# One hybrid layer on eight cores: 720 fp32 products written as three products of rounded pairs, with the weights split on three engines

## The chip, the cores and the metric

The kernel runs on all 8 cores of one Trainium2 chip (two dies of four cores each). The cores do not talk to each other: each makes its own share of the output rows. The metric is device time in microseconds (us) of the slowest core. Engines have short names below: PE is TensorE's matmul side, PEld its weight load, DVE is VectorE, ACT ScalarE, POOL GpSimd, SP SyncE. L743 is line 743 of the profiled kernel.

## The reference

One layer of a streaming encoder in float32, for a prompt of 1024 rows and for 8 streams of 16 new rows each, with shared weights:

```python
h = rmsnorm(x, norm_mix_g)
proj = h @ w_in                      # z | xBC | dt | q | k | v | gate_a | gate_b
...                                  # Mamba-2 scan gives y, stick-breaking attention gives o
branch_a = y.astype(x.dtype) @ w_a
branch_b = o @ w_b
merged = jax.nn.sigmoid(gate_a) * branch_a + jax.nn.sigmoid(gate_b) * branch_b
x = x + merged @ w_out
hf = rmsnorm(x, norm_ffn_g)
x = x + (jax.nn.silu(hf @ w_gate) * (hf @ w_up)) @ w_down
g = jax.nn.sigmoid(rmsnorm(x, norm_ple_g) @ w_ple_gate)
x = x + g * (p.astype(x.dtype) @ w_ple)
```

D_MODEL is 1024, D_FF 2816, PLE_DIM 256. Besides the final norm of x, the outputs are the new K and V rows, convolution rows and scan states.

## The kernel before

**Rows and units.** A core owns 128 prompt rows and 16 sample rows, 144 in all (`OWN`). The scan and the attention need keys, values and states of all 1040 rows (`ROWS`), so those projections are made for all rows on every core; everything else is made for the 144 own rows. Weights come in 87 units through HBM: a unit is 8 k-tiles of 256 columns (1 MB, `w_raw` 128x2048), or for the down projection 11 k-tiles of 128 columns (0.7 MB, 128x1408). The order of units is fixed: 14 prefix units (kinds B, v, x, k) with own-row units C, z and q between them, then ga, gb, wb, wa, wo (4 units each), gate and up in turn (11 each), down (16), emb (1) and pg (4). Three raw slots (`SLOTS`) hold units: unit n+3 is loaded by SP once unit n has been read.

**Two kinds of product.** Prefix units are *split*: ACT writes a rounded copy w_hi of the weights (type fp32r, L1087), DVE subtracts it from the raw weights to get w_lo (L1409), the rows h are kept as h_hi and h_lo, and each k-tile takes three fp32r matmuls: hi x hi, hi x lo and lo x hi (L699, one record each in the trace). The moving operand there has 384, 272 or 256 columns. Own-row units are plain fp32 matmuls on the raw slot (`one_tile`, L743, moving operand 144 columns; `down_part`, L787). A plain fp32 matmul appears in the trace as two records, each with its own weight load.

**Order.** `schedule()` writes one list of events for all engines: a unit's first half (`half`: for an own unit its first tile of 128 output columns) and its second (`block`), with attention steps, norms and loads hung between them. Every engine walks this list and takes its own steps; across engines there are only semaphores. Attention of head group u runs beside the prefix units of group u+1; the last group's runs beside ga and gb.

**After the attention.** wb and wa products are read from their bank by DVE, multiplied with the gates, and added by POOL (`merged`, L1813). wo products are added to x by DVE, which also makes `x_gained` = x times the norm's gain (L1655). gate and up products are scaled by DVE (L1713), gate goes through SiLU on ACT (L1191), POOL multiplies the two (`ffn_act`, L1818), and down adds 22 k-tiles for each pair of output tiles in four units. Results lie in 7 banks in turn. The norm's root and reciprocal (L1278, L1647) are made beside the first gate unit.

Of the kernel before, what the change touches and what calls it, by code (L numbers as in the profile page):

```python
# [26 lines left out]
P = 128  # L27
# [41 lines left out]
SLOTS = 3  # L69
FIRST_BLOCKS = 6  # L70
# [57 lines left out]
SPLIT_UNITS = [n for n, u in enumerate(UNITS) if u.split]  # L128
DOWN_UNITS = [n for n, u in enumerate(UNITS) if u.kind == "down"]
# [31 lines left out]
def schedule():  # L161
# [66 lines left out]
    for kind, what in (("gate", "ffn"), ("pg", "ple")):  # L228
        put(end(kind), ("stat", what))
        before.setdefault(BLOCK_AT[UNIT_AT[kind, 0], 0], []).append(("norm", what))  # L230
# [13 lines left out]
    for ev in out:  # L244
        if ev[0] == "half" and UNITS[ev[1]].kind == "down":
            seq += [("part", n) for n in range(ev[1] - 3, ev[1])]
        seq.append(ev)
    out = []
    for ev in seq:
# [8 lines left out]
        if n is not None and n + SLOTS < len(UNITS):  # L258
            out.append(("load", n + SLOTS))
# [102 lines left out]
def allocate(nc, S, ctx):  # L362
# [15 lines left out]
    S.raw = [sb(f"w_raw{n}", [P, UNIT]) for n in range(SLOTS)]  # L378
    S.w_hi = [sb(f"w_hi{n}", [P, KT, UC + n * NH], F32R) for n in range(2)]
    S.w_lo = [sb(f"w_lo{n}", [P, KT, UC + n * NH], F32R) for n in range(2)]  # L380
    S.h_own = sb("h_own", [P, KT, LEAD + OWN])
    S.v_rows, S.v_s = sb("v_rows", [P, CHUNKS, UC]), sb("v_rows_sample", [TD, UC])

    S.y = sb("y", [P, KT, OWN])
# [4 lines left out]
    S.o = sb("o", [P, KT, OWN])  # L389
# [22 lines left out]
    with ExitStack() as here:  # L412
        S.p_t = sb("p_rows", [P, PLE // P, OWN], at=here)
        S.x = sb("x", [P, KT, OWN], at=here)
        S.sig_a, S.sig_b, S.merged = [sb(n, [P, KT, OWN], at=here) for n in ("sig_a", "sig_b", "merged")]
        S.xg, S.sq, S.act = [sb(n, [P, k, OWN], at=here) for n, k in (("x_gained", KT), ("x_sq", KT), ("ffn_act", FT))]
        S.rstd = [sb(f"rstd{n}", [P, OWN], at=here) for n in range(3)]
        S.gs, S.us, S.sg = [[sb(f"{n}{m}", [P, 2, OWN], at=here) for m in range(2)] for n in ("gate_s", "up_s", "gate_sig")]
        S.emb = sb("embedding", [P, KT, OWN], at=here)
# [24 lines left out]
    with ExitStack() as here:  # L444
        def att(name, shape, dt=F32):
            return sb(name, shape, dt, here)
# [14 lines left out]
    S.raw_in = [sem(f"raw_in{n}") for n in range(SLOTS)]  # L461
# [38 lines left out]

    S.merge_done, S.x_done = count("merge_done", range(4)), count("x_done", LAST_IN_TWO)
# [35 lines left out]
def raw_free(S, n):  # L537
# [4 lines left out]
    if not u.blocks:  # L542
        return S.part_done.at(n)
    return S.done.at((n, u.blocks - 1))
# [48 lines left out]
def sync_program(nc, sp, S, A):  # L593
    def load(n):
        if n >= SLOTS:
            sp.wait_ge(*raw_free(S, n - SLOTS))
        slot = S.raw[n % SLOTS]
        if UNITS[n].kind == "down":
            sp.dma_start(slot[:, 0:DOWN], A["w_down_units"][DOWN_UNITS.index(n)]).then_inc(S.raw_in[n % SLOTS], 16)
        else:  # L600
            m = n if n < DOWN_UNITS[0] else n - len(DOWN_UNITS)
            sp.dma_start(slot[:, :], A["w_units"][m]).then_inc(S.raw_in[n % SLOTS], 16)
# [1323 lines left out]
```

## Time and profile before

| | us |
|---|---|
| median of 2 runs | 790.82 (787.84 and 793.8) |
| the profiled execution, its own time | 791.5 |
| its span on the slowest core (core 5) | 790.0 |
| spans of the other cores | 780.9 to 788.6 |
| PE busy, PEld busy | 745.8, 699.9 |
| DVE, ACT, POOL busy | 310.9, 188.8, 44.8 |
| HBM read | 100.92 MB |

The profile is of one execution. In its rows a matmul's length is from its start to a modelled end in the pipeline, so that neighbours overlap: what a stream of matmuls costs is read from start to start, or from a run's length and count in the chain of work that ended last. A group line gives line, engine, operation, out<-in with shapes, count, then busy us and mean ns of one, then idle time ahead of it and what ended it. The granted clock (PEclk) is a share of TensorE's full 2.4 GHz.

### The profile page before, as it was taken

Reading aid. Unit: us, or ns where it says so; the run is one execution under the profiler, and the core shown is the slowest. Engines: PE = TensorE matmul, PEld = TensorE weight load, DVE = VectorE, ACT = ScalarE, POOL = GpSimd, SP = SyncE. Lnnn points to the kernel's source line nnn. Section 1 sums busy time; section 2 is a strip of 40 time slices with the busy share of each in tenths; the row PEclk is TensorE's granted clock in tenths of the full one; section 3 lists DMA queues with packets and bytes.
Section 4 is the critical chain, followed back from the end, with each engine's and each line's share of the span. In section 5 each row is a group of like instructions: output and inputs, shape, how many; then the busy total and the mean of one; then the engine's idle time right before and its main releaser. Section 6 shows DMA issues by size and latency. Waiting matters only on the chain.

```text
span 790.0 us, 14508 instructions; the slowest of 8 cores (780.9 to 790.0 us)
## 1 busy us (share of the span) xinstructions
PE 745.8 (94%) x5505; PEld 699.9 (89%) x5505; DVE 310.9 (39%) x587; ACT 188.8 (24%) x327; POOL 44.8 (6%) x86
## 2 busy tenths in 40 slices
PE   2979999989999989999999999999999999998996
PEld 2979998979998879789879988998899999998985
DVE  3545757575757542741371064015201211110015
ACT  4654232222141222422322132114100110000013
POOL 0000011010201100000000000000001110100000
PEclk9999999999999999999999999999999999999998
DMA  8872131210240114304012110306477777776881
GB/s 233 272 217 67 54 107 54 82 53 2 81 126 36 40 42 138 107 1 161 16 54 108 54 42 28 108 7 211 157 245 259 263 270 270 268 257 220 242 275 74
DMA packets 21650, 104.72 MB, mean 133 GB/s; under 512 B 2560, under 2 KB 6592, under 8 KB 12624
## 3 DMA queue, kind: packets, MB, share of 16 engines
q1 hardware_dynamic: 21584, 103.80, 39.5%
q8 instruction: 47, 0.77, 0.4%
q14 instruction: 19, 0.16, 0.1%
HBM read 100.92 MB, written 2.87 MB: 131 GB/s over the span
## 4 chain that ended last, share of the span: by engine, by line
PE 84%; DMA 5%; DVE 4%; issue 3%; ACT 2%; DVEq 0%; SPq 0%; POOL 0%; ACTq 0%; POOLq 0%
PE bank L699 37%; PE bank L743 28%; PE bank L787 3%; DMA w_raw<-w_units 2%; DMA w_raw<-w_down_units 2%; PE bank L988 2%; PE bank L953 2%; PE bank L1006 2%; PE bank L891 2%; PE bank L1014 1%; PE bank L882 1%; DMA x_by_row<-x_rows 1%; ACT L1242 1%; PE bank L905 1%; PE bank L970 0%
## 5 line engine op out<-in xcount | busy, mean ns | idle before, releaser
L699 PE MATMUL bank<-h_hi,w_hi 128*128 128x384 f32 (+1 forms) x480 | 164.8, 343 | 15.0 <-DVE w_lo L1400 15.0
L699 PE MATMUL bank<-h_lo,w_hi 128*128 128x384 f32 (+1 forms) x480 | 155.8, 325 | 0.0
L699 PE MATMUL bank<-h_hi,w_lo 128*128 128x384 f32 (+1 forms) x480 | 155.2, 323 | 0.0
L699 PEld LDWEIGHTS bank<-h_hi,w_hi 128*128 128x128 f32 x480 | 91.7, 191 | 23.3 <-issue 22.0
L743 PE MATMUL bank<-x_gained,w_raw 128*128 128x144 f32 x832 | 102.7, 286 | 0.5 <-DMA w_raw<-w_units 0.5
L743 PEld LDWEIGHTS bank<-x_gained,w_raw 128*128 128x128 f32 x832 | 102.2, 190 | 0.7 <-issue 0.7
L699 PEld LDWEIGHTS bank<-h_lo,w_hi 128*128 128x128 f32 x480 | 91.9, 191 | 0.6
L699 PEld LDWEIGHTS bank<-h_hi,w_lo 128*128 128x128 f32 x480 | 91.6, 191 | 0.0
L699 PE MATMUL bank<-w_hi,h_hi 128*128 128x256 f32 (+3 forms) x288 | 83.0, 288 | 0.0
L699 PE MATMUL bank<-w_lo,h_hi 128*128 128x256 f32 (+3 forms) x288 | 82.2, 286 | 0.0
L699 PE MATMUL bank<-w_hi,h_lo 128*128 128x256 f32 (+3 forms) x288 | 81.7, 284 | 0.0
L743 PE MATMUL bank<-h_own,w_raw 128*128 128x144 f32 (+1 forms) x576 | 80.0, 298 | 0.0
L1622 DVE TENSOR_TENSOR_SCAN left<-keep,left 128x512 f32<-128x512 f32 x32 | 41.0, 1281 | 95.8 <-ACT keep L1260 95.7
L743 PEld LDWEIGHTS bank<-h_own,w_raw 128*128 128x128 f32 x576 | 76.0, 198 | 2.9 <-issue 2.4
L699 PEld LDWEIGHTS bank<-w_lo,h_hi 128*128 128x128 f32 (+1 forms) x288 | 52.5, 182 | 0.8
L699 PEld LDWEIGHTS bank<-w_hi,h_hi 128*128 128x128 f32 (+1 forms) x288 | 52.4, 182 | 0.8
L699 PEld LDWEIGHTS bank<-w_hi,h_lo 128*128 128x128 f32 (+1 forms) x288 | 52.3, 182 | 0.7
L787 PE MATMUL bank<-ffn_act,w_raw 128*128 128x144 f32 x352 | 44.6, 287 | 2.8 <-DMA w_raw<-w_down_units 2.5
L787 PEld LDWEIGHTS bank<-ffn_act,w_raw 128*128 128x128 f32 x352 | 43.6, 190 | 3.7 <-issue 3.7
L1272 ACT ACTIVATE weights_t<-bank 128x512 f32<-128x512 f32 (+1 forms) x36 | 20.7, 574 | 66.7 <-PE bank L988 66.4
L1409 DVE TENSOR_TENSOR w_lo<-w_raw,w_hi 128x2048 fp32r<-128x2048 f32 x13 | 29.7, 2286 | 12.6 <-ACT w_hi L1087 12.6
L1460 DVE SCALAR_TENSOR_TENSOR conv_x<-xbc_raw,vectors_sb,conv_x 128x1043 f32<-128x1043 f32 x24 | 31.2, 1302 | 1.5
(227 smaller groups left out, 806.8 us busy)
## 6 DMA issues: line engine op xcount, KB each, us to landing
w_raw<-w_units SPq DMA_DIRECT2D x70, 1024.0 KB, 5.4
w_raw<-w_down_units SPq DMA_DIRECT2D x16, 704.0 KB, 5.3
x_by_row<-x_rows SPq DMA_DIRECT2D x8, 512.0 KB, 6.4
x_in<-x_t SPq DMA_DIRECT2D x4, 768.0 KB, 13.0
k_cache<-k_cache_t SPq DMA_DIRECT2D x4, 512.0 KB, 4.1
v_cache_sb<-v_cache SPq DMA_DIRECT2D x4, 512.0 KB, 5.0
x_in<-x_t SPq DMA_DIRECT2D x2, 544.0 KB, 16.3
w_raw<-w_units SPq DMA_DIRECT2D x2, 512.0 KB, 11.9
```

Source lines behind the costliest of these rows:

```text
L699: last = pe.matmul(out, lhs, rhs, start=(start and m == 0), stop=(stop and m == len(pairs) - 1))
L743: last = pe.matmul(out, raw_tiles(n)[:, k, t * P:(t + 1) * P], rhs(k), start=(k == 0), stop=(k == KT - 1))
L787: last = pe.matmul(out, w[:, k, :], S.act[:, f, :], start=(f == 0), stop=(f == FT - 1))
L882: last = pe.transpose(out[0:m, q * P:(q + 1) * P], S.cx[(2 * g + q) % 3][:, chunk_cols(c)], S.ident)
L891: pe.matmul(S.st[:, 0:HC], S.b_rows[:, c, :], S.dxe[c % 2][:, :], start=(c == 0), stop=(c == CHUNKS - 2))\
L953: last = pe.matmul(S.zb[i][:, :], q[half, pair, 0:P], k[half, pair, keys_], start=True, stop=(part == 0))
L988: last = pe.transpose(out[:, c * P:c * P + m], w[0:m, c * P:(c + 1) * P], S.tables[0:m, 0:m])
L1006: last = pe.matmul(S.ob[64 * i:64 * i + 64, pair * P:(pair + 1) * P], S.v_rows[:, 4 * part + c, (h + i) * HD:(h + i + 1) * HD], w_t[i][:, ...
L1272: last = act.activation(w_t[:, :, 0:m], S.att_tp[:, :].rearrange("p (c m) -> p c m", c=4)[:, :, 0:m], ACT.Copy)
L1409: dve.tensor_tensor(lo, raw, hi.bitcast(F32), ALU.subtract).then_inc(S.lo_done.sem, 1)
L1460: return dve.scalar_tensor_tensor(out, src[:, t:t + n], w, out, ALU.mult, ALU.add)
L1622: dve.tensor_tensor_scan(rev(left, c0, c0 + w), rev(keep, 0, w), rev(keep, 0, w), left[:, c0 + w:c0 + w + 1], ALU.mult, ALU.bypass).then_i ...
```

## The change

720 fp32 matmuls, those of wb, wa, wo, gate, up and down (50 units), become three fp32r matmuls each, as in the prefix. For each of these units ACT writes the rounded weights into one of three high buffers (`own_hi`), DVE subtracts them from the raw weights for 6 of 8 k-tiles (8 of 11 in down), and POOL for the rest (`own_lo`); the low part is written over the raw weights in the slot. The operands are split too: o, y, x_gained by ACT and DVE, merged and ffn_act by ACT and POOL. From ga on there are six slots instead of three (`DEEP`). Unit 0 of each kind takes k-tiles 0 to 5 of both output tiles in its first half, and 6 and 7 in its second. ga, gb, emb and pg keep plain fp32.

```diff
+DEEP = 6
+BY_DVE = 6 * UC
+DOWN_BY_DVE = 8 * P
+HIGHS = 3
+OWN_SPLIT_KINDS = ("wb", "wa", "wo", "gate", "up", "down")
...
+def around_own(events):
+    last_wo = UNIT_AT["wo", 3]
+    out = []
+    for ev in events:
+        ends = ev[0] == "part" or ev[0] == "block" and ev[2] == UNITS[ev[1]].blocks - 1
+        n = ev[1] if ends else None
+        hi = [("own_hi", n + HIGHS)] if ends and n + HIGHS in OWN_SPLITS else []
+        lo = [("own_lo", n + 2, h) for h in range(2)] if ends and n + 2 in OWN_SPLITS and n + 2 != last_wo + 3 else []
+        if n == last_wo:
+            out += [ev, lo[0], ("x_lo", 3), lo[1]] + hi
+        else:
+            out += hi + [ev] + lo
...
 def tensor_program(nc, pe, S):
+    def split_tile(n, t, x_hi, x_lo, ks=range(KT), ready=None):
+        out = acc_of(S, n, 0)[:, t * OWN:(t + 1) * OWN]
+        hi = S.high[OWN_SPLITS.index(n) % HIGHS][:, :].rearrange("p (k c) -> p k c", k=KT)
+        lo = S.low[SLOT_OF[n]][:, 0:UNIT].rearrange("p (k c) -> p k c", k=KT)
+        cols = slice(t * P, (t + 1) * P)
+        for k in ks:
+            if k == 0 or k * UC == BY_DVE:
+                pe.wait_ge(*S.own_lo_done[k > 0].at(n))
+            if ready and k % 2 == 0:
+                pe.wait_ge(*ready(k // 2))
+            for m, (w, x) in enumerate(((hi, x_hi), (hi, x_lo), (lo, x_hi))):
+                last = pe.matmul(out, w[:, k, cols], x(k), start=(t == 0 and k == 0 and m == 0), stop=(k == KT - 1 and m == 2),
+                                 skip_group_check=True)
+        return last
+    def split_product(n, part, x_hi, x_lo, ready=None):
+        if UNITS[n].i:
+            return split_tile(n, part, x_hi, x_lo, ready=ready)
+        for t in range(2):
+            last = split_tile(n, t, x_hi, x_lo, (range(6), range(6, KT))[part], ready)
+        return last
...
-            last = pe.matmul(out, w[:, k, :], S.act[:, f, :], start=(f == 0), stop=(f == FT - 1))
+            if k == 0 or k * P == DOWN_BY_DVE:
+                pe.wait_ge(*S.own_lo_done[k > 0].at(n))
+            for m, (w, x) in enumerate(((hi, S.act_hi), (hi, S.act_lo), (lo, S.act_hi))):
+                last = pe.matmul(out, w[:, k, :], x[:, f, :], start=(f == 0 and m == 0), stop=(f == FT - 1 and m == 2))
...
+    def own_high(n):
+        m = n - HIGHS
+        act.wait_ge(*raw_arrived(S, n))
+        act.wait_ge(*unit_done(S, m if m in OWN_SPLITS else DEEP_FROM - 1))
+        size = DOWN if UNITS[n].kind == "down" else UNIT
+        act.activation(S.high[OWN_SPLITS.index(n) % HIGHS][:, 0:size], S.raw[SLOT_OF[n]][:, 0:size], ACT.Copy)\
+           .then_inc(S.own_hi_done.sem, 1)
...
+    def own_low(n, h):
+        if h:
+            return
+        dve.wait_ge(*S.own_hi_done.at(n))
+        cols = slice(0, DOWN_BY_DVE if UNITS[n].kind == "down" else BY_DVE)
+        dve.tensor_tensor(S.low[SLOT_OF[n]][:, cols], S.raw[SLOT_OF[n]][:, cols], S.high[OWN_SPLITS.index(n) % HIGHS][:, cols].bitcast(F32), ALU.subtract)\
+           .then_inc(S.own_lo_done[0].sem, 1)
...
+            pool.wait_ge(*S.merged_hi.at(m))
+            pool.tensor_tensor(S.m_lo[:, pair, :], v, S.m_hi[:, pair, :].bitcast(F32), ALU.subtract).then_inc(S.merged_lo.sem, 1)
...
+    def own_low(n, h):
+        if h == 0:
+            return
+        pool.wait_ge(*S.own_hi_done.at(n))
+        cols = slice(DOWN_BY_DVE, DOWN) if UNITS[n].kind == "down" else slice(BY_DVE, UNIT)
+        pool.tensor_tensor(S.low[SLOT_OF[n]][:, cols], S.raw[SLOT_OF[n]][:, cols],
+                           S.high[OWN_SPLITS.index(n) % HIGHS][:, cols].bitcast(F32), ALU.subtract).then_inc(S.own_lo_done[1].sem, 1)
```

On PE, the start of wo stands so before (merged is the moving operand, one row per fp32 matmul, tile 0 then tile 1):

```order
L743 MATMUL bank<-merged,w_raw 128x144 [waits read_by_dve,raw_in1,merge_done]
L743 MATMUL bank<-merged,w_raw 128x144
L743 MATMUL bank<-merged,w_raw 128x144 [waits merge_done]
L743 MATMUL bank<-merged,w_raw 128x144
L743 MATMUL bank<-merged,w_raw 128x144 [waits merge_done]
L743 MATMUL bank<-merged,w_raw 128x144
L743 MATMUL bank<-merged,w_raw 128x144 [waits merge_done]
```

and so now, on PE at the same place (w_high_last is a high buffer, w_lo a slot with the low part):

```order
L838 MATMUL bank<-merged_hi,w_high_last 128x144 [waits read_by_dve,own_w_lo_by_dve,merged_lo_done]
L838 MATMUL bank<-merged_lo,w_high_last 128x144
L838 MATMUL bank<-merged_hi,w_lo 128x144
L838 MATMUL bank<-merged_hi,w_high_last 128x144
L838 MATMUL bank<-merged_lo,w_high_last 128x144
L838 MATMUL bank<-merged_hi,w_lo 128x144
L838 MATMUL bank<-merged_hi,w_high_last 128x144 [waits merged_lo_done]
```

Each row of before has become three; the stationary operand changes with every third row only, and the moving operand stays 144 columns wide.

On ACT, between the last gb block and the first gate's root, before:

```order
L1150 ACTIVATE sig_b<-bank 128x288 [waits products_done] x2
L1157 ACTIVATE x_sq<-x 128x288 [waits read_by_dve] x4
L1278 ACTIVATE rstd<-bank,eps 128x144 [waits stat_done]
L1191 ACTIVATE gate_s<-gate_s 128x288 [waits read_by_dve] x2
L1191 ACTIVATE gate_s<-gate_s 128x288 [waits act_done,read_by_dve] x9
```

and now, on ACT from wa's third unit to wo's first:

```order
L1277 ACTIVATE merged_hi<-merged 128x288 [waits merge_done]
L1271 ACTIVATE w_hi<-w_raw 128x2048 [waits raw_in0,products_done]
L1277 ACTIVATE merged_hi<-merged 128x288 [waits merge_done]
L1271 ACTIVATE w_high_last<-w_raw 128x2048 [waits raw_in1,products_done]
L1286 ACTIVATE x_gained_hi<-x,vectors_sb 128x144 [waits read_by_dve]
L1286 ACTIVATE x_gained_hi<-x,vectors_sb 128x144
L1298 ACTIVATE x_sq<-x 128x288 [waits read_by_dve]
```

Ahead of each unit's own step ACT now has a weight copy of 2048 elements, which waits for that unit's products; the last merged_hi, which wo waits for, stands behind such a copy.

## Rows read from the trace of the kernel before

**Rows 1.** The page's first part: busy us, share of the span, instructions.
```profile
PE 745.8 (94%) x5505; PEld 699.9 (89%) x5505; DVE 310.9 (39%) x587; ACT 188.8 (24%) x327; POOL 44.8 (6%) x86
```

**Rows 2.** The chain that ended last, in time: start us, length us, what, count.
```profile
569.70 38.87 PE bank L743 x304
...
628.97 82.32 PE bank L743 x672
```

**Rows 3.** Groups by form, PE, 560 to 790 us.
```profile
L743 PE MATMUL bank<-x_gained,w_raw 128*128 128x144 f32 x832 | 102.7, 286 | 0.5 <-DMA w_raw<-w_units 0.5
...
L787 PE MATMUL bank<-ffn_act,w_raw 128*128 128x144 f32 x352 | 44.6, 287 | 2.8 <-DMA w_raw<-w_down_units 2.5
L743 PE MATMUL bank<-merged,w_raw 128*128 128x144 f32 x128 | 16.1, 287 | 0.2 <-POOL merged L1813 0.2
...
L699 PE MATMUL bank<-p_rows,w_raw 128*128 128x144 f32 x32 | 4.2, 288 | 0.6 <-DMA w_raw<-w_units 0.6
```

**Rows 4.** Timeline of rounded matmuls on PE, 256 moving columns: start us, length us.
```profile
378.27 0.28 PE L699 MATMUL bank<-w_hi,h_hi 128*128 128x256 f32 x1
...
379.21 0.27 PE L699 MATMUL bank<-w_hi,h_lo 128*128 128x256 f32 x1
379.32 0.28 PE L699 MATMUL bank<-w_hi,h_hi 128*16 128x256 f32 x1
...
379.90 0.28 PE L699 MATMUL bank<-w_hi,h_lo 128*16 128x256 f32 x1
```

**Rows 5.** The same with 384 and with 272 moving columns.
```profile
382.64 0.34 PE L699 MATMUL bank<-h_hi,w_hi 128*128 128x384 f32 x1
...
383.88 0.34 PE L699 MATMUL bank<-h_lo,w_hi 128*128 128x384 f32 x1
...
394.24 0.28 PE L699 MATMUL bank<-h_hi,w_lo 128*128 128x272 f32 x1
...
395.36 0.29 PE L699 MATMUL bank<-h_hi,w_lo 128*128 128x272 f32 x1
```

**Rows 6.** Groups by form, PEld: loads of rounded operands, 128 and 16 columns.
```profile
L699 PEld LDWEIGHTS bank<-h_lo,w_hi 128*128 128x128 f32 x480 | 91.9, 191 | 0.6
...
L699 PEld LDWEIGHTS bank<-w_hi,h_hi 128*16 128x16 f32 x32 | 3.0, 94 | 0.7
```

**Rows 7.** Timeline of L1014: weight loads of 128 columns, matmuls with 32.
```profile
355.88 0.97 PEld L1014 LDWEIGHTS bank<-weights_t,v_cache_sb 128*128 128x128 f32 x8
...
355.88 1.08 PE L1014 MATMUL bank<-weights_t,v_cache_sb 128*128 128x32 f32 x8
```

**Rows 8.** Groups by form: copies and subtractions on ACT, DVE, POOL.
```profile
L1409 DVE TENSOR_TENSOR w_lo<-w_raw,w_hi 128x2048 fp32r<-128x2048 f32 x13 | 29.7, 2286 | 12.6 <-ACT w_hi L1087 12.6
L1087 ACT ACTIVATE w_hi<-w_raw 128x2048 fp32r<-128x2048 f32 x13 | 24.8, 1911 | 7.5 <-DMA w_raw<-w_units 5.3 <-PE bank L699 2.2
...
L1818 POOL TENSOR_TENSOR ffn_act<-gate_s,up_s 128x288 f32<-128x288 f32 x11 | 8.8, 803 | 76.9 <-DVE up_s L1713 69.4 <-ACT gate_s L1191 7.4
L1713 DVE TENSOR_TENSOR gate_s<-bank,rstd 128x288 f32<-128x288 f32 x11 | 5.0, 458 | 34.4 <-PE bank L743 34.3 <-DVE rstd L1647 0.2
...
L1797 POOL TENSOR_TENSOR x_sq<-x_sq 128x144 f32<-128x144 f32 x8 | 3.9, 488 | 57.3 <-ACT x_sq L1157 57.3
...
L1400 DVE TENSOR_TENSOR w_lo<-w_raw,w_hi 128x1024 fp32r<-128x1024 f32 x2 | 2.5, 1226 | 1.9 <-ACT w_hi L1076 1.9
```

**Rows 9.** Windows: us, PE, PEld, DVE, ACT, POOL busy, PEclk, DMA share, GB/s.
```profile
565.90:569.30 3.40, 3.40 (x29) 3.13 (x27) 0.00 (x0) 0.00 (x0) 0.00 (x0) 1.00 0.72 292
569.30:572.70 3.40, 3.40 (x16) 3.40 (x16) 0.71 (x3) 0.00 (x0) 0.00 (x0) 0.50 0.00 0
572.70:576.10 3.40, 3.40 (x30) 3.40 (x29) 0.00 (x0) 0.41 (x1) 0.00 (x0) 1.00 0.37 77
...
610.00:711.00 101.00, 100.75 (x823) 100.73 (x822) 14.50 (x34) 9.59 (x18) 11.57 (x18) 1.00 0.76 265
```

More of the change, by code:

```diff
@@ L229, in schedule @@
         put(end(kind), ("stat", what))
-        before.setdefault(BLOCK_AT[UNIT_AT[kind, 0], 0], []).append(("norm", what))
+        first = before.setdefault(BLOCK_AT[UNIT_AT[kind, 0], 0], [])
+        if kind == "gate":
+            first += [("own_lo", UNIT_AT[kind, 0] + 2, h) for h in range(2)]
+        first.append(("norm", what))
+    first = start("ga")
+    for g in range(NG):
+        put(first + 1 + 2 * g, ("y_hi", g))
+        put(first + 2 + 2 * g, ("y_lo", g))
+        put(first + (4 + 3 * g if g < 3 else NE + 3), ("o_hi", g))
+        put(first + (5 + 3 * g if g < 3 else NE + 4), ("o_lo", g))
     out = []
@@ L257, in schedule @@
             n = ev[1]
-        if n is not None and n + SLOTS < len(UNITS):
-            out.append(("load", n + SLOTS))
+        if n is not None:
+            out += [("load", m) for m in NEXT_LOADS[n] if m < DEEP_FROM + SLOTS or not UNITS[n].split]
+        if ev[0] == "block" and ev[1:] == (DEEP_FROM - 1, UNITS[DEEP_FROM - 1].blocks - 1):
+            out += [("load", m) for m in NEXT_LOADS[DEEP_FROM - 1] if m >= DEEP_FROM + SLOTS]
+    return out
+def around_own(events):
[10 more added lines that the diff above has]
+            out += hi + [ev] + lo
+        if ends and UNITS[n].kind == "wo" and n != last_wo:
+            out.append(("x_lo", UNITS[n].i))
+        if ends and UNITS[n].kind == "up":
+            out.append(("act_split", UNITS[n].i))
     return out
@@ L444, in allocate @@
     with ExitStack() as here:
+        S.act_hi, S.act_lo = [sb(n, [P, FT, OWN], F32R, here) for n in ("ffn_act_hi", "ffn_act_lo")]
+        S.gs, S.us = [[sb(f"{n}{m}", [P, 2, OWN], at=here) for m in range(2)] for n in ("gate_s", "up_s")]
+        S.emb = sb("embedding", [P, KT, OWN], at=here)
+    with ExitStack() as here:
         def att(name, shape, dt=F32):
@@ L516, in raw_arrived, with unit_done @@
 def raw_arrived(S, n):
-    return S.raw_in[n % SLOTS], 16 * (n // SLOTS + (n % SLOTS != 0))
+    return S.raw_in[SLOT_OF[n]], 16 * sum(SLOT_OF[m] == SLOT_OF[n] for m in range(1, n + 1))
+def unit_done(S, n):
+    return S.done.at((n, UNITS[n].blocks - 1)) if UNITS[n].blocks else S.part_done.at(n)
 def first_part(j):
@@ L1150, in read_sigmoid, with high_of, step, x_high @@
         act.activation(out[:, 2 * i:2 * i + 2, :], own_block(n), ACT.Sigmoid).then_inc(S.read_a.sem, 1)
+    def own_high(n):
[5 more added lines that the diff above has]
+           .then_inc(S.own_hi_done.sem, 1)
+    def high_of(out, src, ready, done):
+        def step(i):
+            act.wait_ge(*ready(i))
+            act.activation(out[:, 2 * i:2 * i + 2, :], src[:, 2 * i:2 * i + 2, :], ACT.Copy).then_inc(done.sem, 1)
+        return step
+    y_high = high_of(S.y_hi, S.y, S.y_done.at, S.y_hi_done)
+    o_high = high_of(S.o_hi, S.o, S.o_done.at, S.o_hi_done)
+    merged_high = high_of(S.m_hi, S.merged, S.merge_done.at, S.merged_hi)
+    def x_high(i):
+        for k in (2 * i, 2 * i + 1):
+            ins = act.activation(S.xg_hi[:, k, :], S.x[:, k, :], ACT.Copy, scale=S.vec[:, VEC["ffn"]][:, k:k + 1])
+        ins.then_inc(S.x_hi_done.sem, 1)
+    def act_high(m):
+        act.wait_ge(*S.act_made.at(m))
+        act.activation(S.act_hi[:, 2 * m:2 * m + 2, :], S.gs[m % 2][:, :, :], ACT.Copy).then_inc(S.act_hi_done.sem, 1)
     def squares(what, i, ready):
```

135 lines of the change are left out of this document (97 added, 38 removed).

## The prediction

> **What bounds the kernel now.** I read the page's busy line first: PE is busy for 745.8 of 790.0 us, its weight loads for 699.9 [rows 1]. Any change to PE's work before the tail is paid almost in full. Then the chain of waits, from 560 us on. It is one line of PE: 672 records of L743 in 82.32 us, 122.5 ns each, with no other engine between [rows 2]. (The 304 records before them average 127.9 ns; a stretch of half clock lies in them [rows 9].) A plain fp32 matmul is two such records, 245 ns. Last the groups by form, for what the change touches and for what PE waits for there: DMA ends 2.5, 0.6 and 0.5 us of idle time, POOL 0.2 us [rows 3]. So the changed stages are bound by PE alone, and DMA is at a share of 0.76 beside them [rows 9].
>
> **What is removed.** Of the 832 x_gained records 128 belong to pg and stay; 704 go. With 352 of ffn_act and 128 each of merged, o and y [rows 3] (o and y have rows like that of merged) that is 1440 records, the 720 fp32 matmuls: 1440 x 122.5 ns = 176.4 us.
>
> **What is added on PE.** 720 x 3 = 2160 rounded matmuls, each with 144 moving columns and its own load of 128 weight columns. That hi is used twice running saves no load: L699 has 480 loads for the second product too [rows 6]. No rounded matmul of before moves 144 columns, so the spacing t has to be bounded, and there are two laws to choose from.
>
> *By the moving columns.* From start to start 256 columns take (379.21 - 378.27)/8 = 117.5 ns, and with only 16 weight columns to load (379.90 - 379.32)/5 = 116 ns [rows 4]: at that width the load is hidden. 384 columns take 1.24/7 = 177 ns, 272 take 1.12/9 = 124 ns [rows 5]. The slope (177 - 117.5)/128 = 0.465 ns a column leads to 117.5 - 112 x 0.465 = 65 ns at 144 columns.
>
> *By the weight load.* The law above holds only while the load is the shorter. The load of 128 rounded columns lasts 191 ns, that of 16 lasts 94 ns [rows 6]: 97 ns for 112 columns, 0.87 ns each, so 128 columns take the load path for 111 ns, and the other 80 ns are latency, which can overlap. The nearest row with short matmuls is L1014, with 128 weight columns and only 32 moving ones: 8 loads in 0.97 us, the last lasting 0.19, are (0.97 - 0.19)/7 = 111 ns apart, and the 8 matmuls, with a last one of 0.28, 114 ns [rows 7]. Those are halves of plain fp32 matmuls, but their loads are as long as the rounded ones. 32 columns would stream in a small part of that time, so it is the load that sets the pace. 144 moving columns (65 ns) are also fewer than the load allows.
>
> I take t = 112 ns, since two independent readings meet there: 2160 x 112 = 241.9 us. The term is +65.5 us. The Trainium skill, "TensorE: Matmul & The Clock Gate", section "LDWEIGHTS (loading the stationary operand)", puts a load at the number of columns divided by 1.2 GHz, 107 ns here, by which the sum would end 11 us lower. Bounds for t: below, 106 ns, the slope if the latency is read 5 ns higher (230.0 us); above, 124 ns, the pace of the 272-column rounded stream, in case rounded pairs carry some overhead that L1014 does not show (267.8 us).
>
> **Waits removed.** PE's 3.6 us for DMA (2.5 + 0.6 + 0.5) [rows 3] go. A unit of 1 MB had 32 x 122.5 ns = 3.9 us; now it has 48 x 112 = 5.4 us, and three more slots run ahead. -3.6 us.
>
> **Work added on the other engines, per unit of 5.4 us.** ACT: copy 1.91 us [rows 8]. DVE: 1536 elements at (2286 - 1226)/1024 = 1.035 ns each more than the 1024 ones, 1.76 us, and its 0.46 us read of the bank [rows 8]. POOL: (803 - 488)/144 = 2.19 ns an element [rows 8], so 512 elements take 803 + 224 x 2.19 = 1.29 us, and for every second unit two steps of 0.80 us. All are under half of the unit, and stand up to three units ahead: own_hi of unit n+3 starts when n is done, its low parts are made after n+1, and PE wants them after n+2. In down a unit is 33 x 112 = 3.7 us, with 1408 elements to copy (1.91 x 1408/2048 = 1.3 us), and 1.23 us on DVE: still hidden. I cost this at nothing; the cover is some 3 us a unit. Without it, PE would wait for POOL or ACT at the border of each unit.
>
> **The seams.** Where the next product needs the last one's result, a longer chain replaces a shorter one. Before, wo began 0.2 us late. Now, after wa's last matmul, ACT's weight copy stands ahead of merged_hi: 1.91 + 0.44 for merged_hi (as DVE's 0.46) + POOL's 0.80 and some 0.2 us of handing over = 3.4 us. It is wanted only after k-tiles 0 to 5 of both tiles, 36 x 112 = 4.0 us: hidden, barely. At wo to gate DVE's own_low (1.76 us) stands ahead of x_lo: 0.46 + 1.76 + 0.6 + 0.3 = 3.1 us against the same 4.0. At the attention's end own_hi of wb stands ahead of the last weights_t on ACT: about 2.7 us where one half unit (2.0 us) covers it. I put +1.0 us for the three together; between -0.2 and +4.
>
> **The sum**, against the profiled execution's 791.5 us: +65.5 - 3.6 + 1.0 = +62.9, so 854.4 us. That execution is 0.7 us over the median of the two runs (790.8), too little to correct. I say 854.
>
> **Rivals.**
>
> *A. The weight loads hide, and the moving columns rule: faster.* Rounded loads might overlap more deeply than those of plain fp32; they do already start every 117 ns while lasting 191. Then t nears 65 ns: 2160 x 65 = 140.4, a term of -36.0, and 791.5 - 36.0 - 3.6 + 1.0 = 753 us. DMA would allow it: 34 units of 1.05 MB and 16 of 0.72 are 47.2 MB, at 265/0.76 = 349 GB/s [rows 9] 135 us. The change gains below t = (176.4 + 2.6)/2160 = 83 ns. Against it: the load time per column in [rows 6] is of rounded loads themselves, and in L1014, where nothing else is long enough to set the pace, 128-column loads are 111 ns apart [rows 7]. Between the two laws, t from 75 to 90 ns would leave 775 to 807 us, no change. "TensorE: Matmul & The Clock Gate" of the Trainium skill, section "Back-to-back issue gap", gives about 81 ns per matmul for sustained pairs of load and matmul at 128 columns, by which this would be 2160 x 81 = 175.0, a term of -1.4, and 787 us. I give A 0.08: 0.03 under 775 us and 0.05 between.
>
> *B. The clock falls.* After a 3.4 us stretch with L1014's load-paced matmuls the granted clock was 0.50 for 3.4 us, and PE started 16 records where the next stretch has 30 [rows 9]: 1.2 GHz instead of 2.4, and some 1.6 us lost. The new stream is load-paced for 240 us, though with 65/112 of its time streaming, more than L1014's. A dozen such falls would be +19 us, 873; a clock that stays low doubles the load too: 2160 x 224 = 484 us, 1096. For it: the falls come right after the thinnest streams. Against: long stretches with some idle time kept 1.00. 0.03 for more than the range holds.
>
> *C. A wait at unit borders.* PE waits for a POOL or ACT step at each of the 50 units, if two-input subtractions on DVE and POOL slow each other, or the copies come late. The price is at least 1 us for each unit, 50 us, 904; it decides once ACT, DVE or POOL needs over 5.4 us a unit. They need under 2.7. 0.04.
>
> *D. The products don't change.* The order of PE's rows has three rounded rows for one, so this is out.
>
> **Chances.** Load-paced with t from 106 to 124 ns: 0.85. Its own ends: 791.5 + 230.0 - 176.4 - 3.6 + 0.5 = 842 and 791.5 + 267.8 - 176.4 - 3.6 + 4 = 883; two or three short falls of the clock bring the upper one to 885. The range is 842 to 885, and leaves out A, B and C, 0.15, and a little of the main case. Over or under 2% (775 and 807), about what a measurement of this kernel can tell from no change: slower 0.85 + 0.03 + 0.04 and A's slow end (none) = 0.92, less 0.02 for a t just under 90 ns that I haven't thought of: 0.90. Same 0.07, faster 0.03.
>
> **What would show it.** The groups of PE at the new lines with 144 columns should have 2160 matmuls, and the chain should give 112 ns a piece where before it was 122.5; wb to down should take some 242 us. Loads on PEld should start every 111 ns, with PEld busy without a gap, while DVE, ACT and POOL are idle for more than half of it. PE's waits for w_raw DMA should be gone, and the DMA share nearer 0.55 than 0.76. If the pieces are 65 to 90 ns, A holds and the load law is wrong; if they are 112 with PEclk below 0.9 in the stretch, B plays in; if PE's waits name own_hi, own_lo, L1277 or L1987 for more than 4 us, the seams or C were sized wrong.

## The result and the profile after

The changed kernel takes **849.62 us** (median of 11 runs, 848.01 to 867.59); the kernel before 789.94 (10 runs). The ratio is 1.0751, 95% interval 1.0731 to 1.0772: slower by 7.5%. The forecast was 854. Medians are of all executions; ratios leave out those in which the cores of one die ran longer at a lower clock, such as 867.59 and 889.34 us.

The profiled execution took 848.56 us, with spans from 842.5 to 847.0 us and clocks from 0.986 to 0.992; the slowest core is core 2. The page's first part, to be set against [rows 1]:

```profile
PE 806.1 (95%) x6225; PEld 761.9 (90%) x6225; DVE 396.1 (47%) x645; ACT 285.4 (34%) x408; POOL 148.8 (18%) x151
```

PE gained 60.3 us of busy time in a span 57.0 us longer, and 720 instructions (2160 for 1440). POOL tripled, and is still idle for most of the span. The chain that ended last (start us, length us, what, count), against [rows 2]:

```profile
574.83 42.85 PE bank L838 x384
...
618.44 2.19 POOL merged L1985
...
620.71 0.46 ACT merged_hi L1277
...
645.50 112.51 PE bank L838 x1008
758.01 58.96 PE bank L900 x528
```

wb and wa take 42.85/384 = 111.6 ns a matmul, gate and up 112.51/1008 = 111.6, down 58.96/528 = 111.7. Between them the chain leaves PE once, at the seam from wa to wo. One piece of PE's timeline, from start to start:

```profile
645.40 0.28 PE L838 MATMUL bank<-x_gained_lo,w_hi 128*128 128x144 f32 x1
645.52 0.27 PE L838 MATMUL bank<-x_gained_hi,w_lo 128*128 128x144 f32 x1
645.63 0.28 PE L838 MATMUL bank<-x_gained_hi,w_hi 128*128 128x144 f32 x1
...
646.86 0.27 PE L838 MATMUL bank<-x_gained_hi,w_lo 128*128 128x144 f32 x1
```

That is 13 steps in 1.46 us, 112 ns each, and a third product (other weights, w_lo) stands at the same distance as the second, which repeats w_hi. PE's waits from 540 us on (who waits and for whom: us in total, times, longest) are the two that follow; the first is in the tail, where the last norm's squares are summed, and was there before:

```profile
PE bank L1136 <- ACT x_sq L1309: 1.2, 1, 1.2
PE bank L838 <- POOL merged_lo L1987: 0.6, 1, 0.6
```

No wait for a weight transfer is left. Groups by form, core 2, 540 to 860 us (busy, mean ns | idle time before):

```profile
L838 PEld LDWEIGHTS bank<-x_gained_lo,w_hi 128*128 128x128 f32 x240 | 46.1, 192 | 0.0
...
L1271 ACT ACTIVATE w_hi<-w_raw 128x2048 fp32r<-128x2048 f32 x17 | 32.5, 1915 | 39.0 <-PE bank L838 38.9
...
L1992 POOL TENSOR_TENSOR gate_s<-gate_s,up_s 128x288 f32<-128x288 f32 x11 | 23.6, 2143 | 57.2 <-DVE up_s L1884 57.2
...
L2006 POOL TENSOR_TENSOR ffn_act_lo<-gate_s,ffn_act_hi 128x288 fp32r<-128x288 f32 x11 | 8.8, 798 | 0.0
...
L1794 DVE TENSOR_TENSOR w_lo<-w_raw,w_high_last 128x1536 fp32r<-128x1536 f32 x6 | 12.1, 2015 | 0.3 <-ACT w_high_last L1271 0.3
...
L1794 DVE TENSOR_TENSOR w_lo<-w_raw,w_hi 128x1536 fp32r<-128x1536 f32 x6 | 10.5, 1751 | 0.2 <-DVE x L1878 0.2
```

ACT's copies, and most subtractions, cost what [rows 8] let expect. Some of DVE's subtractions of the same size take longer (2015 for 1751 ns). The largest change is L1992, POOL's multiplication of 288 elements, which is the L1818 of [rows 8] under a new line number: 2143 ns for 803. POOL's subtraction of the same size that follows it still takes 798. Windows of gate and up and of down (PE, PEld, DVE, ACT, POOL busy, PEclk, DMA share, GB/s), as [rows 9]:

```profile
645.50:757.50 112.00, 112.00 (x1005) 112.00 (x1005) 45.88 (x43) 50.26 (x45) 56.04 (x41) 1.00 0.54 184
758.00:816.00 58.00, 58.00 (x522) 58.00 (x521) 23.77 (x25) 20.78 (x18) 30.73 (x22) 1.00 0.65 216
```

PE and PEld have no gap, the granted clock is 1.00 (2.4 GHz), and the DMA share fell from 0.76 to 0.54. A stream of matmuls whose spacing is set by their weight loads, as the next section shows it of this one, is called load-paced below.

### The profile page after: what moved, and what is told of

The parts are those of the page before. It is cut to its first block, busy times and chain, and to the rows that moved or that the text cites. A ratio compares the mean times of both kernels' runs of the same rounds, so it can differ in the third digit from the quotient of the medians.

```text
span 847.0 us, 16642 instructions; the slowest of 8 cores (842.5 to 847.0 us)
## 1 busy us (share of the span) xinstructions
PE 806.1 (95%) x6225; PEld 761.9 (90%) x6225; DVE 396.1 (47%) x645; ACT 285.4 (34%) x408; POOL 148.8 (18%) x151
## 4 chain that ended last, share of the span: by engine, by line
PE 88%; DVE 4%; issue 3%; ACT 2%; DMA 2%; POOL 0%; DVEq 0%; SPq 0%; ACTq 0%; POOLq 0%
PE bank L779 35%; PE bank L838 21%; PE bank L823 11%; PE bank L900 7%; PE bank L1101 2%; PE bank L1066 2%; PE bank L1119 2%; PE bank L1004 1%; DMA w_raw<-w_units 1%; PE bank L1127 1%; PE bank L995 1%; DMA x_by_row<-x_rows 1%; ACT L1387 1%; PE bank L1018 0%; PE bank L1083 0%
## 5 line engine op out<-in xcount | busy, mean ns | idle before, releaser
L823 PE MATMUL bank<-h_own,w_raw 128*128 128x144 f32 (+1 forms) x544 | 75.1, 297 | 0.0
L823 PEld LDWEIGHTS bank<-h_own,w_raw 128*128 128x128 f32 x544 | 71.6, 198 | 2.9 <-issue 2.4
L2000 POOL TENSOR_TENSOR w_low<-w_raw,w_hi 128x512 fp32r<-128x512 f32 (+1 forms) x17 | 23.3, 1370 | 259.7 <-ACT w_hi L1271 259.3
L838 PE MATMUL bank<-x_gained_lo,w_hi 128*128 128x144 f32 x240 | 66.3, 276 | 0.0
L838 PE MATMUL bank<-x_gained_hi,w_hi 128*128 128x144 f32 x240 | 65.8, 274 | 0.0
L1271 ACT ACTIVATE w_hi<-w_raw 128x2048 fp32r<-128x2048 f32 (+1 forms) x26 | 45.0, 1730 | 60.1 <-PE bank L838 45.7
L838 PEld LDWEIGHTS bank<-x_gained_hi,w_hi 128*128 128x128 f32 x240 | 46.1, 192 | 0.0
L838 PEld LDWEIGHTS bank<-x_gained_lo,w_hi 128*128 128x128 f32 x240 | 46.1, 192 | 0.0
L838 PE MATMUL bank<-x_gained_hi,w_low 128*128 128x144 f32 x160 | 44.0, 275 | 0.0
```

The costliest lines, as they stand in the source:

```text
L823: last = pe.matmul(out, raw_tiles(n)[:, k, t * P:(t + 1) * P], rhs(k), start=(k == 0), stop=(k == KT - 1))
L838: last = pe.matmul(out, w[:, k, cols], x(k), start=(t == 0 and k == 0 and m == 0), stop=(k == KT - 1 and m == 2), skip_group_check=True)
L1271: act.activation(S.high[OWN_SPLITS.index(n) % HIGHS][:, 0:size], S.raw[SLOT_OF[n]][:, 0:size], ACT.Copy)\
L2000: pool.tensor_tensor(S.low[SLOT_OF[n]][:, cols], S.raw[SLOT_OF[n]][:, cols], S.high[OWN_SPLITS.index(n) % HIGHS][:, cols].bitcast(F32), AL ...
```

## The experiments

They ran in three groups on three chips, each beside the kernel before on the same chip. The first four met a chip on which the kernel before took 814.17 us, its cores at mean clocks of 0.93 to 0.96. Their totals are not set against 849.6; spacings at clock 1.00 can be read in them as elsewhere. The four of the next group (six slots for the first time, all on DVE, half on POOL, four slots) come without a ratio, as the kernel before gave only one time to compare with there, 790.54 us; beside the last four it took 789.7.

### What sets the pace of 112 ns: moving columns halved

```diff
-for m, (w, x) in ...: last = pe.matmul(out, w[:, k, cols], x(k), ...)
+for m, (w, x) in ...: last = pe.matmul(out[:, 0:72], w[:, k, cols], x(k)[:, 0:72], ...)
```

> The changed kernel, but every one of the 2160 rounded matmuls moves only the first 72 of its 144 columns (half of each product is left out); the loads of 128 weight columns, the splits and the transfers stay. Load-paced (my theory): the start-to-start time stays 112 ns and the kernel takes 849 us, unless the clock falls: the stream now fills only some 33 of 112 ns, as thin as ahead of the falls beside L1014, and each 3.4 us at half clock would cost 1.5 to 2 us. Rival, streaming plus a fixed overhead for each rounded pair (65 + 47 ns): 79 ns, so 2160 x 33 = 71 us less, 778 us. Rival, a fixed issue pace for each pair: 112 ns, 849 us.

Measured: 1071.07 us, ratio 1.3146 (1.3110 to 1.3183). The pace kept to the load law, the total to none of the theories. The timeline of core 7, at wb's first matmuls and later in gate:

```profile
575.77 0.29 PE L838 MATMUL bank<-o_hi,w_hi 128*128 128x72 f32 x1
...
576.34 0.28 PE L838 MATMUL bank<-o_hi,w_low 128*128 128x72 f32 x1
...
699.89 0.41 PE L838 MATMUL bank<-x_gained_hi,w_low 128*128 128x72 f32 x1
...
701.38 0.41 PE L838 MATMUL bank<-x_gained_hi,w_hi 128*128 128x72 f32 x1
```

and its window (columns as above):

```profile
600.00:900.00 300.00, 300.00 (x1408) 300.00 (x1408) 67.01 (x67) 71.27 (x67) 78.84 (x61) 0.50 0.28 99
```

At full clock five steps take 0.57 us, 114 ns (the steps of all cores before the clock fell have a median of 112), with half the moving columns. So columns don't set the pace. Then, 573 to 581 us into the span, right as wb began, the granted clock of every core went to 0.50 (1.2 GHz) and stayed there for 454 to 461 us, until the load-paced stages were over: seven steps in 1.49 us, 213 ns. This opened a second question, for later runs.

### Weight columns halved

```diff
-cols = slice(t * P, (t + 1) * P)
+cols = slice(t * P, t * P + 64)        # results in out[0:64, :]
```

> The changed kernel, but each rounded matmul loads only 64 of its 128 weight columns and makes 64 of 128 output rows (the other half is left out); 144 columns still move. Load-paced: the load takes 64 x 0.87 = 56 ns, so the 65 to 67 ns of the moving columns set the pace, and 2160 x 45 ns = 97 us go: 753 us if nothing else comes late; a gate or up unit then lasts 3.2 us, near what its transfer (1 MB) and POOL's steps for a pair of units (about 5.9 of 6.4 us) need, so up to 785 us with waits of PE, but 65 to 70 ns within a tile. Fixed issue pace or streaming plus overhead: 112 ns and 849 us.

Measured: 789.71 us, ratio to the kernel before on this chip 0.9685 (0.9653 to 0.9718). The timeline of core 6:

```profile
650.28 0.23 PE L838 MATMUL bank<-x_gained_hi,w_low 128*64 128x144 f32 x1
...
651.48 0.23 PE L838 MATMUL bank<-x_gained_hi,w_low 128*64 128x144 f32 x1
```

The two rows are 18 steps apart, 67 ns each; the law of the moving columns gave 65. With 64 weight columns the load is short enough for the columns to show, and a pace of 112 ns that belongs to each pair of load and matmul, whatever its columns, is out. Over gate and up the pace was 75 ns, and from wb to emb 82: PE now waited 17.8 us in all from 570 to 760 us (among them for POOL's w_low 5.7 us in 3 waits in wb to up, and for merged_lo 3.7 in 2). That is rival C, alive as soon as a unit takes 3.6 us. The time is 5 us over the upper figure expected, which had allowed for such waits. These waits, of up to 3.2 us, were followed by falls of the clock to 0.50 that ended by themselves after 3.4 us.

### Two products instead of three

```diff
-for m, (w, x) in enumerate(((hi, x_hi), (hi, x_lo), (lo, x_hi))):
+for m, (w, x) in enumerate(((hi, x_hi), (lo, x_hi))):
```

> The changed kernel without the second product of each three (hi x lo of the rows is left out), so 1440 rounded matmuls instead of 2160, and the stationary operand now changes with each one. Load paid by each matmul (my theory): 720 x 111.7 ns = 80 us less, 769 us. Rival, a repeated stationary operand is cheaper (its load is kept, so that the second product cost only its 65 ns and the others more): 47 us less, 802 us.

Measured: 901.95 us, ratio 1.1069 (1.1034 to 1.1105), where 769 was expected. Before the clock fell, the spacing was 112 ns, though now every matmul changes its weights: the repeated w_hi of the full version saves nothing. The chain of core 7 shows where the rest went:

```profile
594.70 2.19 POOL merged L1985
...
598.32 2.79 POOL w_low L2000
...
601.24 38.86 PE bank L838 x181
```

PE waited 2.4 us for POOL's w_low, and from then on it ran at 38.86/181 = 215 ns. On all eight cores the clock fell during this wait or within 2 us of its end, between 594 and 601 us, and stayed at 0.50 for 266 to 270 us. The number of matmuls was right and the step that priced each of them at full clock was wrong.

### One wide product for two k-tiles

```diff
+pe.matmul(wide_out, hi[:, k, cols], x_hi(pair of k-tiles), ...)   # 288 moving columns
+pe.matmul(out, lo[:, k, cols], x_hi(k), ...)                       # 144
```

> The changed kernel with the first two products of each three put into one matmul that loads the high weights once and moves 288 columns (two neighbouring k-tiles of the rows' high part, so the sums are not the layer's and the rows' low part is left out), then low weights by 144 columns. It prices a form in which hi and lo rows lie side by side. Load-paced with the moving columns deciding above 240: 288 columns take 117.5 + 32 x 0.465 = 132 ns, with 112 ns for the low product 244 ns for each k-tile instead of 335: 720 x 91 = 66 us less, 784 us. Rival, a fixed overhead on each matmul (65 + 47): 134 + 47 = 181 and 112, 293 ns: 30 us less, 819 us.

Measured: 803.40 us, ratio 0.9858 (0.9831 to 0.9885). The timeline of core 6:

```profile
649.75 0.34 PE L837 MATMUL bank<-x_gained_hi,w_hi 128*128 128x288 f32 x1
649.93 0.23 PE L839 MATMUL bank<-x_gained_hi,w_low_last 128*128 128x144 f32 x1
...
651.47 0.34 PE L837 MATMUL bank<-x_gained_hi,w_hi 128*128 128x288 f32 x1
```

Seven pairs take 1.72 us, 245 ns a k-tile, as expected (244): 177 from the wide matmul's start, and 67 from the narrow one's. So the narrow matmul's load lies under the wide one's columns, and the matmul of 144 columns again costs 67 ns. The total is 19 us over the 784 expected. Part of that is waits:

```profile
PE bank L837 <- POOL w_lo L2001: 2.3, 1, 2.3
...
PE bank L837 <- POOL merged_lo L1988: 1.2, 1, 1.2
```

They come to 9.4 us on this core. After them the clock fell here too, on seven cores, but for 3.4 us at a time (once 6.8), and it came back within the same stream: with waits as long as that of the version with two products, on the same chip, it is the stream that follows which differs. Two loads and 432 columns thus cost about what a plain fp32 matmul does (245 ns). That form is what x_hi and x_lo side by side as one moving operand would have. By these prices it would tie with fp32 and gain nothing; it was not run.

### The kernel before, with six slots

Plain fp32 stays; only `DEEP = 6` and its slot table go into the kernel before.

> The kernel before, plain fp32 throughout, with only one part of the change: six slots from ga on, with the same order of loads. If the 4 to 5 us that PE lost in the down stage and before emb (182.1 us from wb to emb where 1440 x 122.5 = 176.4) were lost to loads that started too late, they go: 785 us, 0.993 of before. If the transfers were slow and not late, nothing changes: 790 us.

Measured: 784.0 us (782.67 the fastest). Its section from the first down matmul to emb is 43.1 us on every core, 352 x 122.5; in the kernel before it is 46.7 to 49.4. Since this is the best version seen, it was timed again:

> Plain fp32 throughout with six slots from ga on, once more, for an interval against undisturbed runs of the kernel before: 784 us, 0.992 to 0.994 of it, from the down stage, which took 43.1 us on every core in its first run and 46.7 to 49.4 us before.

Measured: **784.68 us, ratio 0.9935 (0.9910 to 0.9960)**. It beats the kernel before by 0.65% and the changed one by 7.6%. Its chain (core 0):

```profile
708.91 43.12 PE bank L801 x352
```

and its waits of PE from 560 us on:

```profile
PE bank L1037 <- ACT x_sq L1182: 1.2, 1, 1.2
PE bank L757 <- POOL merged L1827: 0.2, 1, 0.2
```

From wb to emb it takes 177.3 us, as against 182.1 on core 5 of the kernel before; emb itself takes 3.9 as against 4.7. The waits for weights in the kernel before thus cost 5.6 us on that core. The waits for DMA in three of the rows of [rows 3] come to 3.6.

### The subtractions: all on DVE

```diff
-BY_DVE = 6 * UC
-DOWN_BY_DVE = 8 * P
+BY_DVE = 8 * UC                        # and POOL's own_low returns at once
+DOWN_BY_DVE = 11 * P
```

> The changed kernel with all low parts of the weights made by VectorE (8 of 8 k-tiles, 11 of 11 in down) and none by GpSimd. If the split of the subtraction is hidden, as I costed it: 849 us within 1 us; VectorE needs 2.3 + 0.5 of 5.4 us a unit. If GpSimd's part had been what PE waits for: up to 5 us less. If VectorE comes late at the seams (own_low of 2.3 us ahead of x_lo): 1 to 2 us more.

Measured: 1027.22 us, where 849 to 851 was expected. The cores of one execution part: four have spans of 842 to 860 us at clocks of 0.955 to 0.990, four of 1020 to 1035 at 0.79 to 0.81. All eight waited 1.1 us at the seam from wa to wo. The chain there on core 3:

```profile
617.48 2.73 POOL merged L1985
...
620.88 0.80 POOL merged_lo L1987
...
621.81 18.38 PE bank L838 x86
```

POOL's addition takes 2.73 us in the chain (2.71 by its own duration) beside DVE's subtraction of 2048 elements. After the wait PE runs at 18.38/86 = 214 ns: on cores 1, 3, 4 and 5 the clock fell at 621 to 636 us and stayed at 0.50 for 372 to 376 us.

### The subtractions: half on POOL

```diff
+BY_DVE = 4 * UC
+DOWN_BY_DVE = 6 * P
```

> The changed kernel with GpSimd subtracting half of each unit's low part (1024 of 2048 elements, 640 of 1408 in down) instead of a quarter. GpSimd then needs for a gate and up pair 2 x 2.4 + 2.1 + 0.8 = 7.7 of 10.7 us: still hidden, 849 us, perhaps 1 us more at the seams. If two-input work on VectorE and GpSimd slow each other so much that a quarter was already near the limit, PE waits in each unit and the kernel takes 855 us or more.

Measured: 851.83 us; four of the six executions took 848.85 to 852.38, the other two 897.7 and 962.79. In the profiled one, of 851.27 us, wo takes 22.9 us for 22.2, down 59.6 for 59.0, the longest wait of PE is 0.4 to 0.6 us by core (POOL's w_low), and no clock fell from wb to down. The split between the two engines is nearly free in this direction.

### Four slots

```diff
-DEEP = 6
+DEEP = 4
```

> The changed kernel with four slots instead of six from ga on. A unit now lasts 5.4 us and its transfer about 5.5 us from issue to landing, so one slot beyond the three in work should do: 849 us. If the six slots are what removed PE's waits for DMA, some of those come back: 2 to 5 us more.

Measured: 852.90 us. In the profiled execution, of 855.76 us, wb to down takes what it takes in the changed kernel to within 0.4 us on six cores. On core 0 it takes 0.9 us more, with a wait of 0.6 us in down. On core 7 PE waited 1.0 us for POOL's w_lo in down (`L900`), at the end of a chain that goes back to the landing of a unit of down weights at 800.7 us; the clock fell at 806 us and stayed at 0.50 for 20.5 us, into emb (20.00 us for 93 matmuls). That core has the longest span, 854.2 us. How much of the 3.3 us over the changed kernel the missing slots cost is open, since cores 0 to 3 also had a clock of 0.81 in pg (825 to 838 us).

### Is it DVE's subtraction that slows POOL's addition?

In the changed kernel POOL's `merged` took 2.19 us, [rows 8] has 0.80 for 288 elements. Here DVE's subtraction for wo's second unit waits until merged_lo is done:

```diff
+if n == UNIT_AT["wo", 1]:
+    dve.wait_ge(*S.merged_lo.at(3))
```

> The changed kernel, with one wait more on VectorE: its subtraction for wo's second unit starts only when merged_lo of the last wa unit is done, so it no longer runs beside GpSimd's addition of merged. If GpSimd took 2.19 us there instead of 0.79 because VectorE read two operands at the same time (my theory): the addition is back at 0.8 us, PE's wait of 0.6 us at the start of wo goes, and the kernel takes 849 us, 0.6 us less. Rival, ACT's weight copy ahead of merged_hi sets the seam, or GpSimd is slow for another reason: 2.19 us and the wait stay.

Measured: 1025.82 us, ratio 1.2998 (1.2958 to 1.3037); about 849 was expected. The part on POOL is clear (one tile's instructions by form, core 3, 600 to 640 us; shortest, median, longest):

```profile
L1987 POOL TENSOR_TENSOR merged<-merged,x_gained x3: 802/2180/2182, 601.0 to 611.8; 128x288 f32<-128x288 f32 x3
```

Two additions run beside a subtraction of DVE and take 2.18 us; the last, with DVE held back, takes 0.80. PE's wait for merged_lo went, and the following took its place (core 5):

```profile
PE bank L838 <- DVE w_low_last L1796: 1.0, 1, 1.0
```

The delayed subtraction itself came late, and it was slow in its turn: DVE's operation took 2.74 us instead of 1.75, as one of POOL's had begun just before it. The timelines of core 2 of the changed kernel, and of core 5 here:

```profile
618.21 1.75 DVE L1794 TENSOR_TENSOR w_low_last<-w_raw_last,w_hi 128x1536 fp32r<-128x1536 f32 x1
618.44 2.18 POOL L1985 TENSOR_TENSOR merged<-merged,x_gained 128x288 f32<-128x288 f32 x1 [0.47 <-DVE x_gained L1875]
...
620.43 1.27 POOL L2002 TENSOR_TENSOR w_low_last<-w_raw_last,w_hi 128x512 fp32r<-128x512 f32 x1
620.58 2.74 DVE L1796 TENSOR_TENSOR w_low_last<-w_raw_last,w_hi 128x1536 fp32r<-128x1536 f32 x1 [2.75 <-POOL merged_lo L1989]
```

In both pairs the operation that starts first keeps its time, and the second lasts longer by nearly as much as the two overlap: 1.38 of 1.52 us, and 0.99 of 1.12. On cores 0, 1, 2, 5 and 6 the clock fell at 618 to 627 us, for 369 to 372 us. So the cause of the 2.19 us is shown, and it is also shown that the lost time doesn't depend on which engine keeps PE waiting.

### One unit, or all but one

Only wo's second unit is subtracted wholly by DVE, which lengthens the one operation beside POOL's addition; then the other way round, all units but this one.

```diff
+ALL_BY_DVE = [n for n in OWN_SPLITS if n == UNIT_AT["wo", 1]]
```

> The changed kernel, with one unit of 50, wo's second, subtracted wholly by VectorE (2.3 us instead of 1.8), which makes GpSimd's addition beside it longer and PE's wait for merged_lo 1.1 us instead of 0.6, as in the run with all units by VectorE. If that one wait is what lets the clock fall (my theory): the clock falls near 620 us on some cores and stays at 0.50 until the down stage has ended, those cores need 1020 us and the kernel with them; cores without it 843 us. Rival, the load on VectorE through the whole stage is the cause: no fall, 850 us.

```diff
+ALL_BY_DVE = [n for n in OWN_SPLITS if n != UNIT_AT["wo", 1]]
```

> The other way round: 49 units subtracted wholly by VectorE, and only wo's second shared with GpSimd as in the changed kernel, so that PE's wait at the start of wo is 0.6 us again. Theory: no lasting fall of the clock, 849 us. Rival (VectorE's load through the stage): some cores at half clock for some 370 us, 1020 to 1035 us as with all units.

Measured: one unit 1027.57 us, ratio 1.2995 (1.2947 to 1.3043); all but one 850.08, ratio 1.0761 (1.0733 to 1.0789). With one unit, PE waits 1.1 us for merged_lo on all cores, and four fall:

```profile
core 2: 845.6 us, clock 0.990
core 3: 1023.6 us, clock 0.806
```

Windows of core 3, at the fall, in down, and in the plain fp32 of pg:

```profile
620.40:623.80 3.40, 2.32 (x21) 2.31 (x21) 0.47 (x2) 0.69 (x2) 0.79 (x1) 0.99 0.35 142
623.80:627.20 3.40, 3.40 (x18) 3.40 (x18) 2.40 (x3) 2.21 (x4) 0.85 (x2) 0.50 0.68 207
...
880.00:985.00 105.00, 105.00 (x494) 105.00 (x494) 21.93 (x24) 19.66 (x18) 29.37 (x22) 0.50 0.35 116
997.00:1010.00 13.00, 13.00 (x108) 13.00 (x108) 4.96 (x12) 4.17 (x6) 0.00 (x0) 1.00 0.00 1
```

The first holds the wait (PE busy 2.32 of 3.40 us), the second is full again, but at 0.50. For 372 us the clock does not return, though PE and PEld have no gap in the windows read; it does in the plain fp32 matmuls that follow, in emb. A full-clock core (core 2) does 450 matmuls in 50 us, this one 494 in 105, 213 ns each. With all but one, the wait is 0.6 us and no core falls. So 49 longer subtractions cost nothing that shows, and the fiftieth costs some 178 us (1027.57 less 849.6 or 850.1). The waits and lasting falls of all versions with three products of 144 columns and 128 weight columns, by their profiled executions:

| version | longest wait of PE in the stage | cores at 0.50, for how long |
|---|---|---|
| half on POOL | 0.6 us | none |
| the change | 0.6 us | none |
| all but one by DVE | 0.6 us | none |
| four slots | 1.0 us on one core, late in down | that one, 20.5 us |
| DVE held back | 1.0 us | 5, 369 to 372 us |
| all by DVE | 1.1 us | 4, 372 to 376 us |
| one unit by DVE | 1.1 us | 4, 372 to 376 us |

The other executions, by the spans of their cores, show the same: with one unit by DVE 4 or 5 cores of 8 took over 1015 us, with DVE held back 5 to 8, with all by DVE 3 to 7, and not the same ones each time; no core did in 11 executions of the change and 4 of all but one by DVE. And the length of the wait is not enough by itself: the kernel before had two waits of 1.0 us in down on core 5, among plain fp32 matmuls, and its clock stayed at 1.00 there. What makes one core fall and its neighbour with the same wait not is open. So is whether the moving columns per load count: with 72 the clock fell without such a wait, but on the chip where the kernel before had the lower mean clock, and 72 columns were not run on another.

## Why the prediction came out near, and which terms missed

Against the profiled execution the sum said 854.4, and it is 848.56, 5.8 less. By parts, on the slowest cores:

| part | forecast | measured | difference |
|---|---|---|---|
| new stages, wb to down, seams and all | 242.9 | 242.2 | -0.7 |
| old stages and waits for weights | 180.0 | 182.1 + 0.7 = 182.8 | -2.8 |
| start of wb | as before, 577.0 | 574.6 | -2.4 |
| the rest | 0 | +0.1 | +0.1 |

**The pace** held: 111.7 ns from start to start, the mean over all cores, for 112; 2160 of them make 241.3 us. The rows that carried it were those of loads [rows 6] and the 32-column matmuls of L1014 [rows 7]. What was there an inference from the nearest rows is now shown by two experiments: half the moving columns leave 112 ns, half the weight columns give 67. The rule of 107 ns a load ("TensorE: Matmul & The Clock Gate" in the Trainium skill, section "LDWEIGHTS (loading the stationary operand)") is 5 ns under the measured pace. The 81 ns that the Trainium skill gives on the same page, section "Back-to-back issue gap", and that led to 787 us in rival A, are not borne out: 111.7 with 128 weight columns of this type. A slip in the range: 2160 x 106 ns are 229.0 us and not 230.0, so its lower end belongs at 841; nothing hangs on it.

**The waits for weights** went, as forecast, but were undersized by 2.0 us (3.6 forecast, 5.6 by the run with six slots). PE's idle time in the groups counts only from a modelled end, which lies up to 0.29 us after the last start, so that part of each gap is hidden in a matmul's length: the longest wait in down is listed with 1.03 us and lasts 1320 ns from start to start, 1.20 us over the usual step, and seven such waits, two of them too short for the list, make up the 5.6 us. The start-to-start time of a whole stage, 48.0 us in down against 352 x 122.5 = 43.1, would have told it. The other 0.9 us or so stand between product matmuls even without such waits (177.3 for 176.4), the 0.2 us of wo's start among them. The new stages have 0.9 us too (242.2 for 241.3), and 0.6 of that is the seam.

**The start of wb** is no part of the change. The clock fell six times before it on core 5 of the profiled execution before, and five times on core 2 after; between the cores of one execution wb starts from 569.7 to 574.6 us. Without this difference of 2.4 us the sum would have been 3.4 us too high, not 5.8.

**The seams** came to +0.6 us for a forecast of +1.0, and that this is near is luck. The forecast saw its one uncovered wait at the attention's end (2.7 us for a cover of 2.0); there, and from wo to gate, no core of the profiled execution waited. The seam that it called hidden, from wa to wo, is the one that cost 0.6 us, and by another mechanism. The step that failed is "after wa's last matmul, ACT's weight copy stands ahead of merged_hi". The chain is DVE 0.47, POOL 2.19, ACT 0.46 and POOL 0.80 us with some 0.5 us between, 4.4 us for a cover of 4.0, and ACT's copy of 1.92 us ends before POOL's addition does. The forecast's 3.4 us have no term for that addition: at its price in [rows 8], 0.80 us, it would have been over before the copy. Beside DVE's subtraction it takes 2.19, and alone 0.80 again, in one kernel. "GPSIMD Engine Reference" in the Trainium skill, section "Specifications", says that the two engines share their SBUF interfaces and contend when DVE runs an instruction with two SBUF inputs: the trace agrees. The prediction had named such a slowing in rival C, and priced it only per unit, not in the one place where its cover was 0.6 us.

**The other engines' work** was hidden, and alone it takes what it was costed at: 1915, 1751 and 1281 ns for 1.91, 1.76 and 1.29 us. Where DVE and POOL overlap, some of it takes longer (2015 and 2143 ns above), and stays hidden. "Idle for more than half" holds for DVE (45.88 of 112 us) and ACT, and just fails for POOL (56.04), for the same reason: its operations that start beside one of DVE's last longer. DMA's share came out at 0.54 for 0.55.

**Rival B was under-weighted.** It did not come in the changed kernel, and gave 1096 us for a clock that stays low. The runs with three products that met it at the seam took 1026 to 1028 us, since only the stages from wo on ran at 0.50, and the pace there is 213 ns, not 224. Its argument against, "long stretches with some idle time kept 1.00", was the wrong reading: such stretches of the kernel before are not load-paced (their matmuls stand 122.5 ns apart, loads of that width 112), and in six other versions a fall came and stayed. 0.03 was too little with the seam's length known only to within a microsecond: the change waits 0.6 us there, and versions that wait 1.0 or 1.1 us are the ones that fell. That the changed kernel escaped it by some 0.4 us of waiting is no merit of the forecast.

## What to carry to other kernels

With moving operands this narrow, count weight loads, not columns: a product as three rounded ones pays three loads of 112 ns for the 245 ns of a plain fp32 matmul. Before an edit to a load-paced stream, list its seams and price each step of each seam's chain as it runs beside the other engines' work, above all POOL and DVE where both read two operands, since one wait of about 1 us there cost some 178 us. A deeper ring of slots alone was worth 0.65% and is the version to keep.

## What the runs showed of the hardware

- During or up to some 2.4 us after a wait of 1.0 to 2.4 us in a load-paced stream, the granted clock went from 1.00 to 0.50 on some or all cores and did not return while the stream lasted (up to 376 us with three products), though PE had no gap; it was back at 1.00 in plain fp32 matmuls of the same shape. Waits of up to 3.2 us in the streams with 64 weight columns or with a 288-column matmul for every second one led to falls of 3.4 to 6.8 us; waits of 1.0 us between plain fp32 matmuls led to none.
- At 0.50 the spacing of matmuls with 128 weight columns goes from 112 to 213 ns: loads slow down with the clock.
- POOL's two-input operation on 288 elements takes 0.80 us alone, 2.18 when it starts during a 1.75 us subtraction of DVE and 2.71 during one of 2.28 us. DVE's subtraction takes 2.74 us instead of 1.75 when it starts just after one of POOL's of 1.27 us, which keeps its time.
- With 128 weight columns a matmul of 144 moving columns costs 67 ns when its load lies under a wider one's stream (288 columns, 177 ns).
